# A one-layer encoder trunk on eight cores: raw compressed queries copied out of PSUM, a second engine for the value banks, first sums moved behind value chunks, constants in two loads

### What does this kernel compute?

```python
def hybrid_mixer(h, ...):                      # h = rms_norm(x, g_mix_norm)
    z = h @ w_in
    c_q, c_kv, k_pe, dq, dk, dv, gate_logits = split(z)     # 512, 512, 64, 1024, 1024, 1024, 4096 columns
    q = (rms_norm(c_q, g_q_norm) @ w_uq)       # 8 heads, 128 plain and 64 rotary columns
    kv = (rms_norm(c_kv, g_kv_norm) @ w_ukv)   # 8 heads, 128 keys and 128 values
    y_a = mla_attention(q_nope, rope(q_pe), k_nope, rope(k_pe), v_m) @ w_o_mla
    p = softmax(rope(dq) . rope(dk) / 8)       # two maps per head
    o = (p[0] - lam * p[1]) @ dv               # differential attention, 8 heads
    y_b = (rms_norm(o, g_diff_sub) * (1 - lam_init)) @ w_o_diff
    return (sigmoid(g_a) * y_a + sigmoid(g_b) * y_b) @ w_out
x = x + hybrid_mixer(...)
x = x + memory_cross_attention(rms_norm(x), rms_norm(mem))
x = x + conv_ffn(rms_norm(x))                  # width-3 depthwise convolution, silu(gate) * val
out = rms_norm(x, g_final)
```

### What does the change do?

The diff has five parts.

1. **Constants.** `cst` comes in two loads on SP: 93 columns first, the convolution's 352 columns behind `lamv`. DVE and ACT wait for the second before the convolution.
2. **First sums.** For block 0 alone, `x_sum(0)` stands behind the fourth of 16 rounds of the first three dv tiles, `ckv_sum(0)` behind the 11th in place of the 8th, and dv tile 3 takes bank 7 in place of the next of banks 4 to 6.
3. **Compressed queries.** Fixed banks for the cq tiles. The four tiles of the last group are copied raw to SBUF by ACT (`cq_raw`), which empties their banks; its sum stands behind s_unit(0), its Ln and Exp behind exp_unit(1), its normalisation (`cq_norm(2)`) in DVE's side work of u = 1.
4. **Loads on POOL.** The weights `uq` 0 and `ukv` 0 are loaded behind cq tiles (0, 2) and (2, 1); the three memsets move to before `ukv` 1.
5. **Value banks.** Of the two banks of a d group DVE copies the one that is claimed first, ACT the other, behind exp_unit(u+1) of the group's next unit.

```diff
 CS_GQ, CS_GKV, CS_GDIFF, CS_INV, CS_SIGN = 80, 84, 88, 89, 90
-CS_CW, CS_CB = 91, 91 + 264
-CS_EPS1, CS_EPS2 = 91 + 264 + 88, 91 + 264 + 89
+CS_EPS1, CS_EPS2 = 91, 92
+CS_CW, CS_CB = 93, 93 + 264
 NCST = 91 + 264 + 90
...
 R_KPE, R_DK, R_DQ, R_QP = 0, 4, 36, 60
+CQ_BANKS = [(4, 5, 6, 7), (0, 2, 3, 4), (5, 7, 1, 5)]
+N4_BANKS = [1, 6, 7]
...
 HALO = 256
+def first_bank(g):
+    return (0, 390) if g < 2 else (1, 260)
+def second_bank(g):
+    return (1, 390) if g < 2 else (0, 294)
...
     CST, CMAT = signal("cst_in", 16), signal("cmat_in", 16)
+    CONV = signal("conv_in", 16)
     POS, LAMV = signal("positions_in", 16), signal("lamv_in", 16)
...
     cqn = at(B + 127744, "cqn", [128, 4, Q], BF16)
+    cq_raw0 = at(B + 203840, "cq_raw0", [128, 1, 257], F32)
+    cq_raw1 = at(B + 142912, "cq_raw1", [128, 3, 257], F32)
+    cq_raw = [cq_raw0[:, 0, :], *(cq_raw1[:, i, :] for i in range(3))]
     qpt = at(B + 136000, "qpt", [128, 2, 384], F32)
...
             ckv_tiles(0)
-            x_sum(0)
             for tc in range(3):
...
                     dv_part(0, tc, bank_of["dv", 0, tc], kc)
-                if kc == 7:
+                if kc == 3:
+                    x_sum(0)
+                if kc == 10:
                     ckv_sum(0)
-            dv_tile(0, 3)
+            bank_of["dv", 0, 3] = claim(7)
+            for kc in range(KC):
+                dv_part(0, 3, 7, kc)
             for blk in (1, 2, 3):
...
                     roped(R_DQ + h * 3 + g, ("dq", h // 2), h % 2 * 128, 128, c0, n, lambda kc, c0, n: hA[:, kc, c0:c0 + n])
+            def n4_sum(g):
+                n = QA[g][1]
+                b = claim(N4_BANKS[g])
+                for kc in range(4):
+                    pw.wait_ge(ACT.sem, ACT.at("n4", "sq", g, kc))
+                    m = pe.matmul(ps[:, b, 0:n], lhsT=ones[:, :], rhs=n4_sq[:, g % 2, kc, 0:n], start=kc == 0, stop=kc == 3)
+                m.then_inc(MM.sem, MM.up("n4", "sum", g))
+                emptied[b] = (DVE, ("n4", "w", g))
             for g, (c0, n) in enumerate(QA):
...
                     wv = weights(("cq", cc // 2), KC, 256)
-                    b = bank_of["cq", g, cc] = turn_of(every)
+                    b = claim(CQ_BANKS[g][cc])
                     for kc in range(KC):
...
                     m.then_inc(MM.sem, MM.up("cq", g, cc))
-                    emptied[b] = (DVE, ("cqn", g, cc))
-                    if g and cc == 0 or g == 2 and cc == 3:
-                        gi = g if cc else g - 1
-                        ni = QA[gi][1]
-                        b = bank_of["n4", gi] = turn_of(every)
-                        for kc in range(4):
-                            pw.wait_ge(ACT.sem, ACT.at("n4", "sq", gi, kc))
-                            m = pe.matmul(ps[:, b, 0:ni], lhsT=ones[:, :], rhs=n4_sq[:, gi % 2, kc, 0:ni], start=kc == 0,
-                                          stop=kc == 3)
-                        m.then_inc(MM.sem, MM.up("n4", "sum", gi))
-                        emptied[b] = (DVE, ("n4", "w", gi))
+                    emptied[b] = (DVE, ("cqn", g, cc)) if g < 2 else (ACT, ("cq_raw", cc))
+                    if g and cc == 0:
+                        n4_sum(g - 1)
...
                     if kc == 15:
-                        emptied[b] = (DVE, ("o_read", kind, h, g, a) if kind == "d" else ("o_read", kind, h, g))
+                        by_act = kind == "d" and a == second_bank(g)[0]
+                        emptied[b] = (ACT if by_act else DVE, ("o_read", kind, h, g, a) if kind == "d" else
+                                      ("o_read", kind, h, g))
                 if g == 2 and kc == 15:
...
             s_unit(0)
+            n4_sum(2)
             s_unit(1)
...
+            turn[0] = 3
             for jb in range(8):
...
+            def n4_root(g):
+                w = n4_rstd[:, g // 2, 0:QA[g][1]]
+                aw.wait_ge(DVE.sem, DVE.at("n4", "w2", g))
+                act.activation(out=w, in_=w, func=AF.Ln, bias=ccol(CS_EPS1),
+                               scale=float(1.0 / 512)).then_inc(ACT.sem, ACT.up("n4", "ln", g))
+                aw.wait_ge(ACT.sem, ACT.at("n4", "ln", g))
+                act.activation(out=w, in_=w, func=AF.Exp, scale=-0.5).then_inc(ACT.sem, ACT.up("n4", "rstd", g))
             aw.wait_ge(DVE.sem, DVE.at("rope", R_DQ + 23))
...
                         aw.wait_ge(MM.sem, MM.at("n4", "sum", 0))
-                    act.activation(out=n4_sq[:, g % 2, cc, 0:n], in_=ps[:, bank_of["cq", g, cc], 0:n],
+                    act.activation(out=n4_sq[:, g % 2, cc, 0:n], in_=ps[:, CQ_BANKS[g][cc], 0:n],
                                    func=AF.Square).then_inc(ACT.sem, ACT.up("n4", "sq", g, cc))
-                    if g and cc == 0 or g == 2 and cc == 3:
-                        gi = g if cc else g - 1
-                        w = n4_rstd[:, gi % 2, 0:QA[gi][1]]
-                        aw.wait_ge(DVE.sem, DVE.at("n4", "w2", gi))
-                        act.activation(out=w, in_=w, func=AF.Ln, bias=ccol(CS_EPS1),
-                                       scale=float(1.0 / 512)).then_inc(ACT.sem, ACT.up("n4", "ln", gi))
-                        aw.wait_ge(ACT.sem, ACT.at("n4", "ln", gi))
-                        act.activation(out=w, in_=w, func=AF.Exp, scale=-0.5).then_inc(ACT.sem, ACT.up("n4", "rstd", gi))
+                    if g == 2:
+                        if cc:
+                            aw.wait_ge(MM.sem, MM.at("n4", "sum", 1))
+                        act.activation(out=cq_raw[cc], in_=ps[:, CQ_BANKS[g][cc], 0:n],
+                                       func=AF.Copy).then_inc(ACT.sem, ACT.up("cq_raw", cc))
+                    if g and cc == 0:
+                        n4_root(g - 1)
...
                     exp_unit(u + 1)
+                if u == 0:
+                    n4_root(2)
+                if u and UNITS[u - 1][0] == "d" and UNITS[u - 1][3] == 15:
+                    _, h, g, _ = UNITS[u - 1]
+                    a, n = second_bank(g)
+                    aw.wait_ge(MM.sem, MM.at("pv", u - 1))
+                    if h + g:
+                        aw.wait_ge(DVE.sem, DVE.at("o", "d", *divmod(h * 3 + g - 1, 3)))
+                    act.activation(out=do[:, a].rearrange("p c n -> p (c n)")[:, 0:n], in_=ps[:, 4 + a, 0:n],
+                                   func=AF.Copy).then_inc(ACT.sem, ACT.up("o_read", "d", h, g, a))
                 for step, *what in side[u]:
...
+            aw.wait_ge(CONV.sem, CONV.at("conv"))
             for jj in range(NQ * CPQ):
...
-            for g, (c0, n) in enumerate(QA):
-                w = n4_rstd[:, g % 2, 0:n]
+            def n4_weigh(g):
+                c0, n = QA[g]
+                w = n4_rstd[:, g // 2, 0:n]
                 vw.wait_ge(MM.sem, MM.at("n4", "sum", g))
-                if g == 2:
-                    after("cqn", 0, 3)
-                tt(w, ps[:, bank_of["n4", g], 0:n], rstd_q[:, c0:c0 + n], ALU.mult, "n4", "w", g)
+                if g:
+                    after("cqn", g - 1, 3)
+                tt(w, ps[:, N4_BANKS[g], 0:n], rstd_q[:, c0:c0 + n], ALU.mult, "n4", "w", g)
                 after("n4", "w", g)
                 tt(w, w, rstd_q[:, c0:c0 + n], ALU.mult, "n4", "w2", g)
+            def cq_norm(g):
+                c0, n = QA[g]
                 vw.wait_ge(ACT.sem, ACT.at("n4", "rstd", g))
                 for cc in range(4):
-                    v.scalar_tensor_tensor(out=cqn[:, cc, c0:c0 + n], in0=ps[:, bank_of["cq", g, cc], 0:n],
-                                           scalar=ccol(CS_GQ + cc), in1=n4_rstd[:, g % 2, 0:n], op0=ALU.mult,
-                                           op1=ALU.mult).then_inc(DVE.sem, DVE.up("cqn", g, cc))
+                    if g == 2:
+                        vw.wait_ge(ACT.sem, ACT.at("cq_raw", cc))
+                    v.scalar_tensor_tensor(out=cqn[:, cc, c0:c0 + n], in0=cq_raw[cc] if g == 2 else
+                                           ps[:, CQ_BANKS[g][cc], 0:n], scalar=ccol(CS_GQ + cc), in1=n4_rstd[:, g // 2, 0:n],
+                                           op0=ALU.mult, op1=ALU.mult).then_inc(DVE.sem, DVE.up("cqn", g, cc))
+            n4_weigh(0)
+            cq_norm(0)
+            n4_weigh(1)
+            cq_norm(1)
+            n4_weigh(2)
...
                     vw.wait_ge(MM.sem, MM.at("rope_turned", r))
+                    if r == R_QP:
+                        after("cqn", 2, 3)
                     tt(qpt[:, 1, 0:n], ps[:, b, 0:n], sin_lo[:, c0:c0 + n], ALU.mult, "rope_sin", r)
...
                     after("o", "d", *divmod(h * 3 + g - 1, 3))
-                for a in (0, 1) if g < 2 else (1, 0):
-                    n = 390 if g < 2 else (294, 260)[a]
-                    v.tensor_copy(out=do[:, a].rearrange("p c n -> p (c n)")[:, 0:n],
-                                  in_=ps[:, 4 + a, 0:n]).then_inc(DVE.sem, DVE.up("o_read", "d", h, g, a))
+                a, n = first_bank(g)
```

(30 more changed lines are left out.)

### What does the profiler show before the change?

The page is one execution under the profiler, slowest core; times in us unless marked ns, Lnnn a source line. Parts: engine busy times, 40 slices in busy tenths (PEclk is TensorE's granted clock), DMA queues, the critical chain, the costliest instruction groups (busy, mean ns, idle before and its releaser), DMA issues.

```text
span 2414.7 us, 44815 instructions; the slowest of 8 cores (2409.5 to 2414.7 us)
## 1 busy us (share of the span) xinstructions
PE 2361.5 (98%) x17401; PEld 1515.6 (63%) x17401; DVE 1207.9 (50%) x2103; ACT 1008.6 (42%) x1488; POOL 161.9 (7%) x396
## 2 busy tenths in 40 slices
PE   6999998999999999999999999999999999999998
PEld 2444465777777776666666666664666466546656
DVE  5745574545454443453333345763566356526645
ACT  3535674888888884121112356220122022102236
POOL 1000020000010000000000000000000000000000
PEclk9999999999999999999999999999999999999999
DMA  9514223000001003465648532444344444454443
GB/s 242 139 36 60 46 36 46 11 8 11 9 10 30 7 6 54 91 111 97 126 94 175 88 53 36 73 86 75 66 77 83 75 71 79 85 88 79 74 78 140
DMA packets 39372, 172.11 MB, mean 71 GB/s; under 512 B 3840, under 2 KB 8832, under 8 KB 30976
## 3 DMA queue, kind: packets, MB, share of 16 engines
q0 software_dynamic: 30240, 138.49, 33.5%
q1 hardware_dynamic: 8928, 30.78, 3.9%
HBM read 293.05 MB, written 8.39 MB: 125 GB/s over the span
## 4 chain that ended last, share of the span: by engine, by line
PE 95%; ACT 1%; DMA 1%; DVE 1%; issue 1%; POOL 0%; DVEq 0%; ACTq 0%; POOLq 0%
PE ps L874 25%; PE ps L886 13%; PE ps L738 9%; PE ps L509 7%; PE ps L656 7%; PE ps L757 5%; PE ps L745 5%; PE ps L470 5%; PE ps L629 4%; PE ps L637 2%; PE ps L639 2%; PE ps L440 2%; PE ps L594 1%; PE ps L769 1%; PE ps L802 1%; PE ps L530 1%
## 5 line engine op out<-in xcount | busy, mean ns | idle before, releaser
L874 PE MATMUL ps<-h,wslg 128*128 128x342 bf16 (+1 forms) x4224 | 615.8, 308 | 0.0
L874 PEld LDWEIGHTS ps<-h,wslg 128*128 128x128 bf16 x4224 | 409.8, 97 | 205.4
L1061 ACT ACTIVATE pT<-ps 128x768 bf16<-128x768 f32 (+1 forms) x576 | 418.2, 741 | 82.0 <-PE ps L639 31.9
L1188 ACT ACTIVATE cbuf<-ubuf,cst 128x1025 f32<-128x1025 f32 x88 | 109.3, 1242 | 548.1 <-DVE ubuf L1231 548.1
L886 PE MATMUL ps<-aT,wslg 128*128 128x512 bf16 (+2 forms) x1320 | 271.1, 365 | 0.0
L738 PE MATMUL ps<-hA,wslg 128*128 128x342 bf16 (+1 forms) x1440 | 224.2, 308 | 0.0
L886 PEld LDWEIGHTS ps<-aT,wslg 128*128 128x128 bf16 x1320 | 127.6, 97 | 139.3
L629 PE MATMUL ps<-dqm,dk 128*128 128x384 bf16 (+1 forms) x768 | 175.1, 310 | 12.6 <-ACT pT L1061 5.7
L738 PEld LDWEIGHTS ps<-hA,wslg 128*128 128x128 bf16 x1440 | 139.6, 97 | 69.4
L656 PE MATMUL ps<-dv,pT 128*128 128x129 bf16 x2048 | 182.8, 220 | 0.0
L1697 DVE SCALAR_TENSOR_TENSOR cbuf<-ubuf,cst,cbuf 128x1025 f32<-128x1025 f32 x88 | 113.2, 1287 | 128.7 <-ACT cbuf L1188 128.7
(11 more groups left out here) (263 smaller groups left out, 2858.0 us busy)
## 6 DMA issues: line engine op xcount, KB each, us to landing
wslg<-wflat POOLq DMA_DIRECT2D x103, 512.0 KB, 6.0
wslg<-wflat POOLq DMA_DIRECT2D x23, 1024.0 KB, 13.1
wslg<-wflat POOLq DMA_DIRECT2D x28, 704.0 KB, 7.2
wsl<-wflat POOLq DMA_DIRECT2D x11, 1024.0 KB, 10.3
xst<-xkv SPq DMA_DIRECT2D x10, 1024.0 KB, 6.9
xst<-xkv POOLq DMA_DIRECT2D x6, 1024.0 KB, 27.4
xa<-xq SPq DMA_DIRECT2D x2, 2050.0 KB, 18.3
xb<-xq SPq DMA_DIRECT2D x2, 2050.0 KB, 16.2
```

What stands on the lines that cost most here:

```text
L874: m = pe.matmul(ps[:, b, 0:n], lhsT=wv[:, kc, :], rhs=h3[:, kc, c0:c0 + n], start=kc == 0, stop=kc == KC - 1)
L1061: act.activation(out=pT[:, u % 4, :, 0:n], in_=ps[:, u % 2 * 2:u % 2 * 2 + 2, 0:n], func=AF.Exp, scale=float(64.0 ** -0.5 if kind == "d" e ...
```

### What were the times without the change?

| | us |
|---|---|
| median of 3 runs | 2417.09 |
| lowest and highest run | 2416.16 and 2602.21 |
| the profiled execution | 2416.83 |
| its slowest core's span (core 1) | 2414.7 |
| spans of the other cores | 2409.5 to 2413.1 |
| TensorE busy in that span | 2361.5 (98%) |
| VectorE, ScalarE, GpSimd busy | 1207.9 (50%), 1008.6 (42%), 161.9 (7%) |

### What happened to the run time?

The median of six runs was **2405.22 us** (2404.10 us the fastest), beside 2416.66 us for the kernel before on the same chip.

A forecast was written before the change was run, and what follows sets the result against it. TensorE (PE), 95% of the chain, was taken as the bound, so only its idle or half-clock time pays. 2416.83 - 1.1 - 8.6 = 2407.1 us profiled, median 0.26 higher: 2407.4 us, range 2404 to 2412.

The forecast's parts named there:

- Part 1, -0.6 us: Start of kernel: 0.18 MB off a full 242 GB/s stream saves at most 0.7 us, at least nothing; 0.6 taken.
- Part 2, with part 1 -1.1 us: First sums: PE arrives 3.6 us earlier, then waits about 3 us for `accb(1)`; x_sum(1) moves from 67.72 to 66.6.
- Parts 3 and 4, -8.6 us: End of cq tiles: waits and half-clock time go, s_unit(6) at 412.05 against 420.70; bounds -6 to -10.
- The walk through banks and engines: Modelled starts from cq tile (2, 2) at 401.46 to s_unit(6) at 412.05, with 0.55 us waiting before s_unit(4).
- Part 5, nothing: Attention: 24 value-bank copies moved to ACT fit its idle time and cost nothing; range 0 to +2 us.
- Attention as long as before: From s_unit(6) to its end, attention was to take as long as before within 1 us.
- The base: Savings were subtracted from the profiled execution's 2416.83 us; the median was put 0.26 us above the result.
- (a): Rival: the new 3 us wait before x_sum(1) lets the clock fall, costing 1.5 us, total 2408.9; chance 0.25.
- (b): Rival: first sums keep all 3.6 us because `accb(1)` comes earlier with PE, total 2404.3; chance 0.07.
- (c): Rival: end of cq gives only 6 us, clock still falling or head 0's first weights late, total 2410; chance 0.12.
- (d): Rival: ACT's copies delay awaited exponentials at 24 group ends, 0.5 us each, +12, total 2419.4; chance 0.04.
- (e): Rival: stall moves to s_unit(0), waiting for ACT's raw copy behind the second group's Ln and Exp, about 2413; chance 0.04.

The follow-up runs named there:

- e1: Kernel before with only the constants split into two loads: median 2415.80 us, ratio 1.0001 to the kernel before.
- e2: Kernel before with only the first sums of block 0 moved: median 2414.38 us, ratio 0.9999 to the kernel before.
- e6: Changed kernel with ACT copying both value banks of each d group, DVE none: median 2408.49 us, ratio 0.9959 to the kernel before.
- e9: Changed kernel run again with nothing else altered: ratio 0.9957 to the kernel before, no median given.
- e3: Kernel before with only the compressed-query changes and the loads on POOL: median 2406.23 us, ratio 0.9962 to the kernel before.
- e4: Changed kernel with DVE copying both value banks again, ACT none: median 2406.44 us, ratio 0.9960 to the kernel before.
- e7: Changed kernel with the load of `uq` 0 held until the last cq tile is done: median 2410.84 us, ratio 0.9970 to the kernel before.
- e10: Kernel before with the 0.23 MB of constants loaded twice ahead of x on SP's queue: ratio 1.0015 to the kernel before, no median given.

### Why was the prediction right or wrong?

- **What bounds the kernel.** Right: only PE's idle time and its time at the lower level paid. DVE's 24 copies fewer, 13 us of its time, returned 0.3 us.
- **Part 1, -0.6 us.** Wrong. The step that failed is that PE's waits for the weights and DVE's for x "are for data in that stream", one stream in which every byte taken out counts for whoever waits. What e1 shows in its place is two queues, of which only SP's moved, by 0.5 to 0.6 us, while PE waits for POOL's; the total moved by +0.07 us. The 242 GB/s is also a mean of the first 60 us and no rate of every stretch: from 8 to 12 us both queues together moved 0.91 MB, 228 GB/s, and from 16 to 20 us 1.14 MB, 285 GB/s. The effect is the other end of the range given, nothing. By the Trainium skill ("DMA: Bandwidth & Descriptors", the table at its start) a transfer should have at least 512 B for the full rate. The sentence on it in the prediction gave the right total for a reason that the trace does not bear out: the first load landed in 1.8 to 2.4 us on the cores of e1, and in 2.7 to 3.3 us with all its columns.
- **Part 2, with part 1 -1.1 us.** The mechanism was right: both waits gone, `accb(1)` unmoved (66.66 after, 66.64 before), a new wait ahead of x_sum(1). The size that was off is the 3.6 us by which PE was to arrive earlier, and with it the new wait, put at 3 us and found at 0 to 2.2, mean 1.1. The 3.6 is core 1's, whose two waits were the longest of the eight. The same two waits on cores 0 to 7 of before add up to 0.6, 3.6, 2.0, 1.7, 3.4, 0.5, 1.3 and 1.6 us, mean 1.9: a core that is late for other reasons finds its data ready. From the means, x_sum(1) would come at 67.48 - 1.9 = 65.6 and waits until 66.64 + 0.14 = 66.8, so the new wait is 1.2 and the gain 0.7. On the after's profile six cores also lost 0.6 to 2.7 us in the stretch at 0.81. The gain is -0.45 in that pair of profiles and -0.97 in e2, but x_sum(1) of kernels equal to that point differs by up to 1.2 us (65.95 in e6, 67.12 in e9), so that no single pair can size this step. All of them can: with the old first sums x_sum(1) came at 67.48, 67.67 and 68.30 (before, e1, e3), with the new ones at 66.51, 66.78, 65.95, 66.81, 67.12 and 67.03, which is 1.1 us earlier in the mean; the mean span of e2's executions gives 0.85. The forecast sum was 1.1, of which 0.6 were part 1's that did not come: that it fits is in part luck.
- **Parts 3 and 4, -8.6 us.** Right on the mean core, at -8.33 and -8.34, and this is in part luck: the sum was made on core 1, and there it was -9.57 (352.98 to 343.41), as core 1 of before was the slowest of the eight over this passage. The walk through banks and engines held: no wait before tile (2, 2), and a clock of 1.00 on all eight cores where before it was 0.50 to 0.70 in 410 to 415 us on all eight. Inside it one term was mis-sized, the new idle time. From the start of tile (2, 2) to s_unit(6) the walk has 10.6 us and core 4 takes 9.8. There is no wait of 0.55 before s_unit(4), and PE idles 0.32 before s_unit(2), where the walk had 0.87 us between the end of s_unit(1) and it. ACT, core 4:

```profile
404.82 1.55 ACT L1092 ACTIVATE pT<-ps 128x768 bf16<-128x768 f32 x2
406.30 0.51 ACT L1063 ACTIVATE n_rstd<-n_rstd,cst 128x257 f32<-128x257 f32 x1
406.90 0.42 ACT L1066 ACTIVATE n_rstd<-n_rstd 128x257 f32<-128x257 f32 x1
407.23 0.47 ACT L1117 ACTIVATE qpa<-ps 128x384 bf16<-128x384 f32 x1
407.60 1.50 ACT L1092 ACTIVATE pT<-ps 128x768 bf16<-128x768 f32 x2
```

The three small operations take 1.3 us between exp(1) and exp(2), not 1.5, and the exponentials follow at once. The absolute times differ little: the 412.05 of the walk is without the 1.1 us of parts 1 and 2, so s_unit(6) was forecast at 410.95 and came at 410.31 on core 4, at 411.73 on core 1 and at 410.45 in the mean. The move of the memsets and that of the loads were not tried one without the other.
- **Part 5, nothing.** Nearly right: it gained 0.34 us (e4) where nothing was given, with a loss allowed for in the range and a gain not. The step that was off is that no wait of PE hung on these copies: with 24 of them moved, PE waits 0.7 us less for exponentials on every core. How the one brings the other was not followed. A copy on ACT takes 0.49 us, on DVE 0.55; both are seen in the first group's end:

```profile
421.55 0.50 ACT L1108 ACTIVATE do<-ps 128x390 f32<-128x390 f32 x1
421.92 0.83 ACT L1092 ACTIVATE pT<-ps 128x768 bf16<-128x768 f32 x1
...
423.21 0.81 ACT L1092 ACTIVATE pT<-ps 128x768 bf16<-128x768 f32 x1 [0.46 <-PE ps L648]
```

ACT copies the bank, does the next exponential, and then idles 0.46 us for PE: the cover of the earlier trace rows, used in part. I had looked only for whether the copy would push an exponential.
- **Attention as long as before.** Off by 0.87 us, of which part 5 has 0.34. The other 0.4 to 0.5 comes with parts 3 and 4 (e3 516.62 against 517.18, 517.02, 517.05 and 517.06 in the four kernels without them). PE's waits for exponentials fell by 0.6 us with it (8.1 to 7.5 us on each core of e3 and e4), but which step of parts 3 and 4 does it wasn't tried, and its cause stays open.
- **The base.** The sum was made from the profiled execution's slowest core. The time of the profiled execution fell by 11.8 us, against 9.7. Between the two slowest cores this is 0.8 before x_sum(1), 9.6 from there to s_unit(6), 0.9 in attention, -0.4 in the rest, and 0.9 that lies outside the cores' spans (2416.83 - 2414.7 = 2.1 before, 2405.07 - 2403.8 = 1.3 after), which no view here explains. So the 2 us by which the time lies below the forecast are the undersized step on core 1, the shorter attention and this last 0.9, less what the first stage and the rest gave back.
- **Rivals.** (a) is real and rare: one core in eight in four of the six profiled executions with this wait, none in the after's and e6's. It costs that core 1.7 us, so it doesn't set the time unless that core is the slowest anyway. (b) is refuted by `accb(1)`. (c) is what e7 makes, at a median of 2410.84 us; it needs the load late. (d) is refuted at 0.14 us a copy where it asked for 0.5. (e) did not appear: nothing stands before s_unit(0).

### What carries over to other kernels?

When a wait is taken away, put down when its engine arrives at the next thing that another engine makes on its own pace; if the slack there is less than the gain, move that reader too, behind work that needs nothing new: of 1.9 us of waits removed on the mean core about 1 was kept here, and more came only with one more line. Read the wait on every core before it is priced, as the slowest core's (3.6 us here) can be twice the mean. Long single gaps of PE are worth more than their length where the granted clock falls behind them: by the forecast's sum on core 1, whose total came out at 8.6 forecast and 9.6 measured, 6.7 us of gaps carried 3.2 more. And a saving of bytes is one only on the queue that somebody waits for.

### What did the runs show of the hardware?

- Of two queues that load at once SP's moved about twice what POOL's did (0.58 against 0.33 MB from 8 to 12 us before, 0.64 against 0.28 in e10), yet 0.23 MB ahead of a 1 MB chunk on SP's queue put the chunk off by 5.6 us (e10), since its bytes then moved beside POOL's traffic and behind a pause of 2 us. Taking 0.18 MB away brought it forward by 0.6 us on the mean of the executions, and moved no chunk of POOL's queue (e1).
- A granted clock of 0.81 appears in stretches of some 5 to 15 us on several cores of a die at once, in a kernel whose mean granted clock is 0.995 to 0.999: on die 0 near the end of before, on two cores of die 0 and all four of die 1 in 50 to 67 us of after, on die 1 again at 2370 to 2380 us of after, and at these places in none of the profiled executions of the other kernels. It cost 0.6 to 2.7 us where it came and it is not tied to a wait of PE: the tile rows in it have no gap. The Trainium skill ("TensorE: Matmul & The Clock Gate", Part 1) tells of a limit of 13/16 of the clock that takes a whole die once three of its cores run dense matmuls, and holds while the load lasts. The value, 0.81, agrees; here all eight cores run matmuls throughout, it lasts only for these stretches, and once it took two cores of a die and not the other two.
- How long PE idled does not tell by itself whether the clock falls behind it. It fell behind 2.10 us on one core of e7 and stayed behind 2.19 and 2.70 on two others at the same place. Behind the wait of 1.20 us before the first gate matmuls it fell on two cores of after, core 4 among them (the first 16 matmuls of 342 columns took 4.16 us in place of 2.49), on none of before and on six of e7.
- Where PE meets only short waits and keeps its clock, the time repeats to a hundredth: from x_sum(1) to s_unit(6) every core of e3 takes 343.40 or 343.41 us, and attention repeats within 0.03 us in the means of after, e7 and e9. Ahead of it two profiled executions of kernels equal to that point differ by up to 1.2 us in the means at 67 us, and the rest behind attention by up to 1.7 us between kernels that do the same there. The first stage needs several executions, or the spans of all of them.
